# First dilated key group held in five tiles in place of six

### Which function is being tuned?

```python
DIL_PATTERNS = ((128, 1), (512, 4), (2048, 16))
DIL_KEYS = 128

def project(h, w_in, pos):
    z = h @ w_in
    ...
    qb = rope_partial(zb[:, :, 0], pos)
    kb = rope_partial(zb[:, :, 1], pos)
    vb = zb[:, :, 2]

# a query sees itself and 128 earlier keys at distance dil
dist = qi + DIL_KEYS - kj
mask = (dist >= 0) & (dist <= DIL_KEYS) & (kpos >= 0)
sc = jnp.where(mask[:, None], sc, -jnp.inf)
```

### Which lines change?

Group 0's tiles now start at token columns 0, 224, 352, 480 and 608 in place of 0, 128, 256, 384, 512 and 640: tile 0 and four tiles that are offset by 96 columns, columns 224 to 735. A tile's first column replaces its number throughout. The columns of group 0's keys go from 776 to 648; its two pieces go from 388 and 388 columns to 272 (two runs of 136, read with a gap) and 376. The scale of the values, one number per token, is copied into shifted positions by two small DMAs. The mask comes in three DMAs in place of one. The dilated heads have nine key blocks in place of ten, in three groups of up to four transposes as before.

```diff
-B_BLOCKS = sum(map(len, GROUP_TILES))
+NEAR = 2 * P - WIN[0] // 4
+TILE_STARTS = ((0, *range(NEAR, NEAR + 4 * P, P)), (0, P), (0, P))
+B_BLOCKS = sum(map(len, TILE_STARTS))
...
 def pieces_of(section):
+    if section == 0:
+        return [slice(0, 2 * OWN), slice(2 * OWN, columns_of_keys(0))]
...
+def under_keys(flat, section, p):
+
+    cols = pieces_of(section)[p]
+    if section > 0:
+        return flat[:, cols]
+    skipped = DEC_T + NEAR - OWN
+    if p > 0:
+        return flat[:, cols.start + skipped:cols.stop + skipped]
+    return flat[:, 0:2 * (OWN + skipped)].rearrange("p (r c) -> p r c", r=2)[:, :, 0:OWN]
...
+        rstd_near = sb(ctx, "p_rstd_near", [P, 4])
...
-        widths = (columns_of_keys(0) + columns_of_keys(1), TOK, columns_of_keys(2))
+        widths = (TOK, TOK, columns_of_keys(2))
...
-                    sp.dma_start(mask[:, :], d["c_dilated"]).then_inc(s_mask, 16)
+                    sp.dma_start(mask[:, 0:P], d["c_dilated"][:, 0:P]).then_inc(s_mask, 16)
+                    sp.dma_start(mask[:, P:5 * P], d["c_dilated"][:, NEAR:NEAR + 4 * P]).then_inc(s_mask, 16)
+                    sp.dma_start(mask[:, 5 * P:], d["c_dilated"][:, 6 * P:]).then_inc(s_mask, 16)
...
+            pool.wait_ge(s_rstd, 1)
+            pool.dma_start(rstd_near[0:P // 4, :], rstd[3 * P // 4:P, 1:5]).then_inc(s_near, 16)
+            pool.dma_start(rstd_near[P // 4:P, :], rstd[0:3 * P // 4, 2:6]).then_inc(s_near, 16)
...
-                                mm = nc.tensor.matmul(banks[:, i * 512:i * 512 + cols.stop - cols.start],
-                                                      a[:, k, j * P:(j + 1) * P], b[:, k, cols],
+                                mm = nc.tensor.matmul(like_keys(banks[:, i * 512:], 0, p),
+                                                      a[:, k, j * P:(j + 1) * P], under_keys(b[:, k, :], 0, p),
...
-                    nc.scalar.activation(val[buf][:, at, :], z[:, 0:CW], ACT.Copy, scale=rstd[:, t:t + 1]).then_inc(s_evac, 1)
+                    if n == 0 and i == 1:
+                        act.wait_ge(s_near, 32)
+                    nc.scalar.activation(val[buf][:, at, :], z[:, 0:CW], ACT.Copy,
+                                         scale=rstd_of(tiles_of(n)[i])).then_inc(s_evac, 1)
```

More of the change, by code:

```diff
@@ L66, in tiles_of @@
 def tiles_of(section):
-    return GROUP_TILES[section] if section < NG else tuple(range(NT))
+    return TILE_STARTS[section] if section < NG else tuple(range(0, SEQ, P))
 def taken(flat, at, n, w):
@@ L167, in pieces_of, with like_keys @@
     return [slice(w * j // n, w * (j + 1) // n) for j in range(n)]
+def under_keys(flat, section, p):
[6 more added lines that the diff above has]
+    return flat[:, 0:2 * (OWN + skipped)].rearrange("p (r c) -> p r c", r=2)[:, :, 0:OWN]
+def like_keys(flat, section, p):
+    cols = pieces_of(section)[p]
+    flat = flat[:, 0:cols.stop - cols.start]
+    return flat.rearrange("p (r c) -> p r c", r=2) if section == 0 and p == 0 else flat
 def last_of(chunk):
@@ L409, in prompt @@
         dec_sum = sb(ctx, "p_decsum", [P, DEC_T])
-        widths = (columns_of_keys(0) + columns_of_keys(1), TOK, columns_of_keys(2))
+        widths = (TOK, TOK, columns_of_keys(2))
+        assert columns_of_keys(0) + columns_of_keys(1) <= TOK
         kT = [sb(ctx, f"p_kT{u}", [P, 2, w]) for u, w in enumerate(widths)]
-        held = (NT, NT, len(GROUP_TILES[2]))
+        held = (NT, NT, len(TILE_STARTS[2]))
         val_flat = [sb(ctx, f"p_val{u}", [P, 2 * TOK if u < 2 else n * CW]) for u, n in enumerate(held)]
@@ L492, in prompt @@
         s_rstd = sem("p_rstd_made")
+        s_near = sem("p_rstd_moved_to_near_tiles")
         s_diag = sem("p_diagonal_made")
@@ L601, in values_done, with tile_columns, rstd_of @@
             return turn("values", u, 0)
-        def tile_columns(t):
-            return slice(DEC_T + t * P, DEC_T + t * P + P)
+        def tile_columns(start):
+            return slice(DEC_T + start, DEC_T + start + P)
+        def rstd_of(start):
+            if start % P:
+                return rstd_near[:, (start - NEAR) // P:(start - NEAR) // P + 1]
+            return rstd[:, start // P:start // P + 1]
         def keys_at(section):
@@ L615, in values_at @@
                 return (section - NG + 1) % 2, i
-            return ((0, i), (0, len(GROUP_TILES[0]) + i), (2, i))[section]
+            return ((0, i), (0, len(TILE_STARTS[0]) + i), (2, i))[section]
         def queries_at(section):
@@ L637, in b_pieces @@
             at = 0
-            for g, tiles in enumerate(GROUP_TILES):
+            for g, tiles in enumerate(TILE_STARTS):
                 j = 0
@@ L856, in first_keys @@
                         for p in reversed(range(FIRST)):
-                            cols = pieces_of(0)[p]
                             for j in range(2):
                                 i = j * FIRST + p
-                                mm = nc.tensor.matmul(banks[:, i * 512:i * 512 + cols.stop - cols.start],
-                                                      a[:, k, j * P:(j + 1) * P], b[:, k, cols],
+                                mm = nc.tensor.matmul(like_keys(banks[:, i * 512:], 0, p),
+                                                      a[:, k, j * P:(j + 1) * P], under_keys(b[:, k, :], 0, p),
                                                       start=(k == 0 and step == 0), stop=(k == KT - 1 and step == 2))
@@ L1225, in _ @@
                         nc.scalar.activation(vn[rows_, :], z[rows_, CW:2 * CW], ACT.Copy, scale=rstd[rows_, NT:NT + 1])
-                    t = tiles_of(n)[i]
-                    nc.scalar.activation(val[buf][:, at, :], z[:, 0:CW], ACT.Copy, scale=rstd[:, t:t + 1]).then_inc(s_evac, 1)
+                    if n == 0 and i == 1:
+                        act.wait_ge(s_near, 32)
+                    nc.scalar.activation(val[buf][:, at, :], z[:, 0:CW], ACT.Copy,
+                                         scale=rstd_of(tiles_of(n)[i])).then_inc(s_evac, 1)
                 elif kind == "turn_k":
@@ L1431, in _ @@
                     _, cols, dst = key_piece(n, i)
-                    rotate(dst, tab[:, 0, cols], tab[:, 1, cols], swapped[:, 0:cols.stop - cols.start])
+                    p = i % len(pieces_of(n))
+                    rotate(like_keys(dst, n, p), under_keys(tab[:, 0, :], n, p), under_keys(tab[:, 1, :], n, p),
+                           like_keys(swapped[:, :], n, p))
                 elif kind == "rope_q":
@@ L1463, in _ @@
                         dve.wait_ge(s_o, n - 3)
-                    dve.wait_ge(s_mask, 16 if n < BH else 32)
+                    dve.wait_ge(s_mask, 48 if n < BH else 64)
                     if n >= 1:
```

### Where does the old version spend its time?

One profiled execution on the slowest core, in us unless ns is written; L12 is line 12 of the kernel. 1 busy time (PEld: TensorE's weight loads), 2 busy tenths in 40 slices (PEclk: granted clock), 3 DMA queues, 4 the chain that ended last, 5 costly groups with the idle time before them and its releaser, 6 DMA issues.

```text
span 601.4 us, 11804 instructions; the slowest of 8 cores (599.1 to 601.4 us)
## 1 busy us (share of the span) xinstructions
PE 584.9 (97%) x4816; PEld 531.2 (88%) x4816; DVE 271.0 (45%) x678; ACT 198.9 (33%) x445; POOL 95.9 (16%) x122
## 2 busy tenths in 40 slices
PE   6999999999999999999999999999999999999995
PEld 6999998888789888889788888888999999999995
DVE  2683886522365325642465425654553632221002
ACT  3873245234225223323243324324353310001110
POOL 4830201121123322232222211000000000000000
PEclk9898999999999999999999999999999999999999
DMA  8997437633257868789363625239987698888980
GB/s 233 308 299 251 142 28 230 188 116 120 87 174 214 171 213 236 219 223 267 141 200 105 212 101 176 87 108 308 275 286 242 204 292 286 279 286 290 292 271 37
DMA packets 34869, 123.24 MB, mean 205 GB/s; under 512 B 5776, under 2 KB 9520, under 8 KB 31824
## 3 DMA queue, kind: packets, MB, share of 16 engines
q1 hardware_dynamic: 25056, 83.33, 44.2%
q0 software_dynamic: 9760, 39.16, 22.1%
HBM read 119.97 MB, written 7.96 MB: 213 GB/s over the span
## 4 chain that ended last, share of the span: by engine, by line
PE 90%; DVE 4%; DMA 2%; ACT 2%; issue 2%; SPq 0%; DVEq 0%
PE p_z L953 18%; PE p_z L933 18%; PE m_b L1806 13%; PE m_b L1822 7%; PE p_z L1052 5%; PE p_z L923 4%; PE p_t L1003 4%; PE p_scores L988 3%; PE p_scores L860 2%; PE p_z L1039 2%; PE m_b L1786 2%; PE p_z L1020 2%; DMA p_prob<-xT 2%; PE p_scores L980 2%; PE p_t L994 1%
## 5 line engine op out<-in xcount | busy, mean ns | idle before, releaser
L953 PE MATMUL p_z<-p_whi,h_hi 128*128 128x256 f32 x336 | 98.1, 292 | 0.5 <-ACT p_val L1227 0.5
L953 PE MATMUL p_z<-p_wlo,h_hi 128*128 128x256 f32 x336 | 94.2, 280 | 0.0
L953 PE MATMUL p_z<-p_whi,h_lo 128*128 128x256 f32 x336 | 94.2, 280 | 0.0
L1806 PE MATMUL m_b<-m_h,ring 128*128 128x136 f32 x672 | 78.2, 279 | 0.0
L1806 PEld LDWEIGHTS m_b<-m_h,ring 128*128 128x128 f32 x672 | 78.0, 190 | 0.0
L933 PE MATMUL p_z<-h_hi,p_whi 128*128 128x344 f32 (+1 forms) x224 | 73.5, 328 | 0.0
L953 PEld LDWEIGHTS p_z<-p_whi,h_hi 128*128 128x128 f32 x336 | 63.2, 188 | 9.0 <-issue 4.5
L933 PE MATMUL p_z<-h_lo,p_whi 128*128 128x344 f32 (+1 forms) x224 | 71.1, 318 | 0.0
L933 PE MATMUL p_z<-h_hi,p_wlo 128*128 128x344 f32 (+1 forms) x224 | 71.0, 317 | 0.0
L953 PEld LDWEIGHTS p_z<-p_wlo,h_hi 128*128 128x128 f32 x336 | 63.3, 188 | 0.0
L953 PEld LDWEIGHTS p_z<-p_whi,h_lo 128*128 128x128 f32 x336 | 63.3, 188 | 0.0
(11 more groups left out here) (299 smaller groups left out, 910.9 us busy)
## 6 DMA issues: line engine op xcount, KB each, us to landing
ring<-w_own SPq DMA_DIRECT2D x90, 512.0 KB, 5.0
p_raw<-w_sections SPq DMA_DIRECT2D x13, 1024.0 KB, 8.3
old_win_sample<-state_win POOLq DMA_DIRECT2D x8, 512.0 KB, 9.1
p_kT<-w_sections SPq DMA_DIRECT2D x3, 1024.0 KB, 12.5
p_pages<-xT SPq DMA_DIRECT2D x4, 516.0 KB, 14.6
p_prob<-w_sections SPq DMA_DIRECT2D x2, 1024.0 KB, 7.1
p_pages<-w_sections SPq DMA_DIRECT2D x2, 1024.0 KB, 7.2
p_raw<-w_own SPq DMA_DIRECT2D x4, 512.0 KB, 5.2
```

The source lines that it names most:

```text
L953: mm = nc.tensor.matmul(z[:, 0:CW], a[:, k, tok], b[:, k, :], start=(k == 0 and part_ == 0), stop=(k == KT - 1 and part_ == 2))
L1806: mm = nc.tensor.matmul(out, w[:, k * P:(k + 1) * P], h2[:, k, :], start=(k == 0), stop=(k == KT - 1))
```

### What were the times without the change?

| what | before |
|---|---|
| median of 3 runs | 603.33 us (603.24 to 604.79) |
| span of the profiled execution, slowest core | 601.4 us |
| spans of the 8 cores | 599.1 to 601.4 us |
| TensorE matmul busy | 584.9 us, 97% |
| TensorE weight load busy | 531.2 us, 88% |
| VectorE busy | 271.0 us, 45% |
| ScalarE busy | 198.9 us, 33% |
| GpSimd busy | 95.9 us, 16% |
| mean DMA rate | 205 GB/s |
| TensorE's share of the chain that ended last | 90% |

### What happened to the run time?

Change in run time: -1.1%.

| | before | after |
|---|---|---|
| median | 603.29 us (602.88 to 604.79, 4 runs) | 596.88 us (596.14 to 597.35, 4 runs) |
| span of the profiled execution, slowest core | 601.4 us | 595.1 us |
| mean of the eight cores' spans in that profile | 600.3 us | 594.3 us |
| TensorE matmul busy | 584.9 us | 577.1 us |

The ratio is 0.989, with a 95% interval of 0.9873 to 0.9906: 6.4 us faster, inside the range that was given, and 0.8 us above the 596.1 us that were forecast.

What follows compares the result with a forecast made beforehand. TensorE was taken to bound the kernel, busy without a gap from 15.9 us in the early stage; savings of 2.1, 2.84 and 2.9 us, less a smaller matmul's cost, sum to 7.6 us, less 0.4: 596.1 us, range 594.7 to 598.6.

Steps and rivals of the forecast that it cites:

- the first keys: Group 0's first key product, 776 to 648 columns: 18 of 24 matmul groups on the chain lose 0.116 us each, 2.1 us.
- one value tile: Group 0's values: one tile fewer, half of the 5.68 us that 48 matmuls take, saves 2.84 us.
- one key block in each of four heads: Dilated heads: a tenth less scores and value products, one transpose fewer, 0.72 us a head, 2.9 us in four.
- 0.4 us for loads: Taken off the saving: weight loads near their bandwidth, and VectorE's and ScalarE's splits close behind, may keep about 0.4 us.
- The 4.5 us that the prediction called one wait: Early stage: TensorE's one large wait, 4.5 us for the first activation slabs, before 15.9 us.
- the ways to the other side: Mask pieces and scale copies delay weight loads, or the gapped operand runs at half speed: 8 us of waits, 604 us.

### Why was the prediction right?

It said that TensorE bounds the kernel, so that the matmul time taken off behind 15.9 us comes off the end, in three terms that sum to 7.6 us (the first keys, one value tile, one key block in each of four heads), less 0.4 us for loads. Direction and range held: 603.29 us became 596.88. The main cause is the one named: TensorE does less work (577.1 us busy in place of 584.9) on a chain that is nearly all TensorE. The largest term shows it best: with only one value tile computed a second time in the changed kernel, it took 599.63 us in place of 596.88. Two of the three terms were too large, though, and a part of the gain came from elsewhere.

- The value tile was priced at 2.84 us, half of a row of 48 matmuls. Between the two kernels the stretch of section 0's values went from 18.33 to 15.48 us, so 2.85. In its stretch this term was exact, since the tile stood in a row of pieces with no wait between them on either side.
- The dilated heads were priced at 0.72 us each, 2.75 us in four after the cost of one smaller matmul. They gave 2.18 us. The mis-sized part is the transpose: it was taken to cost about as much as a value matmul, 0.24 us, and is one entry of 0.11 us in the trace. The Trainium skill's page "TensorE: Matmul & The Clock Gate", section "Terms", says of the transpose mode that it is four times faster for fp32; the trace agrees in direction, but here the factor is 2.2, 0.11 us against the 0.24 us of a matmul of the same size. With scores down by 0.20 us, values by 0.22 and a transpose of 0.11 a head is worth 0.53 us. Putting TensorE's part of a tenth block back lengthened that stretch by 2.23 us.
- The first keys were priced at 2.1 us on the path, with 0.4 us off the whole for loads that come too late. The price per group was right (0.60 us after, 0.705 before), but less than half of it reached section 2's keys: 0.97 us between the profiles, and with the 776 columns put back alone the kernel took 598.0 us, 1.1 us more (0.4 us by the cores' mean span), not 2.1. The step that failed was reading slack from one row: the next weights landed by 28.98 us and were used at 33.90, so 2.1 us seemed to fit. But four slices of a split on ScalarE and VectorE take 2.2 us behind each landing, and ScalarE's list has evictions behind them that free what TensorE writes next: of a query product in front of section 1's keys, of a key product in front of the second query product. With 648 columns TensorE waits 0.6 to 1.0 us at these two places; with 0.5 MB of loads left out, or with 776 columns, 0.1 us or less.
- A further part of the first term went within the first keys: the three profiles with 776 columns end them at 29.6 us on the mean and the four with 648 at 28.1, so 1.5 us and not 2.1 there. The matmul starts say why: the engines that prepare the activations had too little slack. The first keys go through the activations in eight slabs of 128 rows, 12 matmuls each. From the third slab on, the 72 matmuls take 12.7 to 13.2 us with 776 columns at full clock and 11.1 to 12.1 with 648, on the mean 1.3 us less. In 15 of the 32 core records with 648 columns the matmuls of at least one of the last five slabs start within 0.08 us of VectorE's finishing the low part that they read, in none of the 24 with 776. And GpSimd's last copy of the slabs, which the first query product reads, was done 1.0 to 2.1 us before that product started on 19 of the 20 core records at full clock with 776 columns; with 648, on 17 of the 21 core records at full clock, the product started 0.14 to 0.16 us behind the copy. This slack was in no row that the prediction read. Another 0.2 us came from an earlier start of the third slab (16.4 and 16.2 us on the mean), for which no cause is shown. Of the 32 core records 11 also show a stretch at half clock that starts at 14 to 18 us, behind the wait for the third slab, against 4 of 24; there the 72 matmuls take 12.4 and 14.3 us on the mean. That the change makes such stretches more frequent isn't shown. The 4.5 us that the prediction called one wait were two, the longer 2.5 us; its sum didn't use them.
- The allowance of 0.4 us was too small for these losses (1.1 us together), and two small things weren't foreseen. The time from the last FFN matmul to the end grew from 7.8 to 8.2 us on every core of all five kernels built on the changed one, and on none of the two built on the one before. About 0.3 us of it lies between SyncE's last branch and its drain; what makes it is open. And on three cores of the profile before, a stretch at half clock had cost some 1.5 us each (0.57 us on the mean). In the other profiles it stands on three of eight cores of the kernel before with half a chunk less, and on 0, 0, 0, 1 and 2 of the five built on the changed one; whether the change makes it rarer stays open, so as far as is known these 0.57 us are luck.
- The small copies of the scales, the three mask pieces and the gapped operand, named as the ways to the other side, cost nothing that shows: with all three in place and 776 columns, the way from the end of the first keys to section 2's keys took 13.48 us as before (13.47), and the stretch of section 0's values got shorter by one whole tile.

Summed up in the cores' means: 0.97, 2.85 and 2.18 us from the three terms, 0.57 from the clock, less 0.22 at the second and third value chunks on two cores and 0.34 at the end, is 6.0 us in the profiles, and 6.4 in the medians of the slowest core. Without the clock's part it would be 5.4 us in the profiles, and by estimate (596.88 and 0.57) about 597.5 us in the medians, still in the range.

### What carries over to other kernels?

Where a row of matmuls stands without waits on both sides, its time comes off that stretch in full (2.85 us of 2.84 here); where the stretch runs beside loads at full rate, look up for each later product when its data landed, what must be done with it, and what stands behind that work in the same engine's list, before crediting the saving. Slack is counted from the landing plus the whole preparation, not from the landing alone, and for every operand: here the tightest was a copy on GpSimd, 1.0 us ahead of its use. And read the price of each kind of instruction from its own rows: a transpose isn't a matmul of the same shape.

### What did the runs show of the hardware?

- A moving operand of two runs of 136 columns with a gap of 96 between them took no measurable extra time: four matmuls, two of 272 and two of 376 columns, 0.60 us, where 388-column ones without a gap give 0.59 us for as many columns. With 504 columns in place of 376 the four took 0.71 us, the 0.705 us of four of 388.
- A wait of TensorE of 1.9 to 3.1 us in front of the third slab is followed on some cores by 3.4 us at a granted clock of one half (1.2 GHz), and 72 matmuls of 388 columns then take 14.1 to 14.4 us in place of 12.7 to 13.2 us. On other cores the same wait is followed by none.
- On two cores of the profile after, ScalarE waited 1.7 and 1.8 us for a transpose that TensorE had finished 3.6 and 3.8 us before by its own record, and TensorE lost about 1 us there. The other six cores didn't have it, nor had any core of the kernel before; with the 776 columns put back one core had it (1.7 us), with the tenth block put back two (1.3 and 0.6 us). What makes it is open.
